# Moving 27 fetched row sets from span 0's picking to span 1's convolution and output projection

### What does this kernel compute?

```python
def peer_ffn(h, wq, keys, u_tab, v_tab):
    q = (h @ wq).reshape(B, S, PEER_HEADS, 2, PEER_HALF)
    s = jnp.einsum('bshcd,hcnd->bshcn', q, keys).astype(jnp.float32)
    top_s, top_i = lax.top_k(s, PEER_TOPK)
    cand = top_s[..., 0, :, None] + top_s[..., 1, None, :]
    cand_s, cand_i = lax.top_k(cand.reshape(B, S, PEER_HEADS, PEER_TOPK * PEER_TOPK), PEER_TOPK)
    ...
    expert = e1 * PEER_NKEYS + e2
    gates = jax.nn.softmax(cand_s, axis=-1).astype(h.dtype)
    ...
    def block(args):
        xt, it, gt = args
        u = jnp.take(u_tab, it, axis=0)
        act = jax.nn.gelu(jnp.einsum('pd,pkd->pk', xt, u)) * gt
        vv = jnp.take(v_tab, it, axis=0)
        return jnp.einsum('pk,pkd->pd', act, vv)
```

### Which lines change?

Span 0's own picking holds 14 row sets in place of 42. Span 1's convolution holds 34 in place of 20, the output projection 27 in place of 14, and the stretch after span 1's picking 11 in place of 10.

```diff
-ROWS = {"norm": 6, "lora": 4, "turn": 4, "low": 8, "head": 28, "conv": 20, "scan": 68,
-        "gate": 4, "w_out": 14, "norm2": 8, "side": 40}
+ROWS = {"norm": 6, "lora": 4, "turn": 4, "low": 8, "head": 28, "conv": 34, "scan": 68,
+        "gate": 4, "w_out": 27, "norm2": 8, "side": 40}
 POINTS = 4
-OWN = [max(0, 3 * (i - POINTS) // 2 + 2) for i in range(HEADS * POINTS)]
+OWN = [max(0, (i - POINTS) // 2 + 1) for i in range(HEADS * POINTS)]
```

### Where does the old version spend its time?

One profiled execution on the slowest core, in us unless ns is written; L12 is line 12 of the kernel. 1 busy time (PEld: TensorE's weight loads), 2 busy tenths in 40 slices (PEclk: granted clock), 3 DMA queues, 4 the chain that ended last, 5 costly groups with the idle time before them and its releaser, 6 DMA issues.

```text
span 3748.7 us, 52712 instructions
## 1 busy us (share of the span) xinstructions
PE 3435.8 (92%) x22838; PEld 2916.8 (78%) x22838; DVE 2644.1 (71%) x3298; ACT 838.4 (22%) x1004; POOL 836.0 (22%) x516
## 2 busy tenths in 40 slices
PE   8999998994799986688999688999999999999998
PEld 6899977884578875644888677888888888888886
DVE  3875644599788459974799767777777777777745
ACT  2552223001023001100001432222222222222233
POOL 0000000122411123232122003333333333433300
PEclk9999999997899998789999999999999999999999
DMA  3432225688777778887788568999999999999854
GB/s 129 147 136 92 82 92 211 253 337 321 291 258 292 282 275 299 290 327 294 297 320 324 227 228 334 377 373 383 378 381 387 394 377 385 389 378 381 346 192 178
DMA packets 177255, 1071.69 MB, mean 286 GB/s; under 512 B 16256, under 2 KB 49152, under 8 KB 49408
## 3 DMA queue, kind: packets, MB, share of 16 engines
q0 software_dynamic: 73728, 536.90, 37.1%
q1 hardware_dynamic: 100992, 514.64, 36.4%
q10 hardware_dynamic: 2304, 16.78, 1.1%
HBM read 1047.29 MB, written 20.97 MB: 285 GB/s over the span
## 4 chain that ended last, share of the span: by engine, by line
PE 59%; DVE 25%; DMA 8%; issue 6%; ACT 2%; POOL 0%; DVEq 0%; SPq 0%; ACTq 0%
PE bank L882 22%; PE bank L638 12%; DVE gath L1264 7%; DVE acc L1270 3%; PE bank L660 3%; DMA gath<-in_peer_v,pick_i 3%; PE bank L908 3%; PE bank L909 3%; PE bank L910 3%; PE bank L634 2%; PE bank L832 2%; PE bank L635 2%; PE bank L636 2%; DMA gath<-in_peer_u,pick_i 2%; DMA h<-in_peer_v 1%
## 5 line engine op out<-in xcount | busy, mean ns | idle before, releaser
L638 PE MATMUL bank<-hT,ring 128*128 128x256 f32 (+1 forms) x3680 | 809.8, 380 | 18.8 <-DVE hT L1359 17.4
L638 PEld LDWEIGHTS bank<-hT,ring 128*128 128x128 f32 x3680 | 694.5, 190 | 123.6 <-DVE hT L1359 18.0
L1770 POOL DMA_INDIRECT gath<-in_peer_u,pick_i x256 | 335.2, 1309 | 1729.6 <-DVE dots L1264 985.2
L1770 POOL DMA_INDIRECT gath<-in_peer_v,pick_i x256 | 500.6, 1956 | 973.0 <-DVE acc L1270 921.9
L1270 DVE SCALAR_TENSOR_TENSOR acc<-gath,gates,acc 128x2048 f32<-128x2048 f32 x256 | 601.1, 2348 | 85.1 <-DMA gath<-in_peer_v,pick_i 77.3
L1264 DVE CUSTOM_DVE_ANT_0 gath<-gath,h 128x2048 f32<-128x2048 f32 x256 | 583.0, 2291 | 60.1 <-DMA gath<-in_peer_u,pick_i 54.1
L882 PE MATMUL bank<-hT,ring 128*128 128x256 f32 x2656 | 582.9, 379 | 7.0 <-DVE S L1725 7.0
L882 PEld LDWEIGHTS bank<-hT,ring 128*128 128x128 f32 x2656 | 502.3, 190 | 81.0 <-DVE S L1725 8.7
L908 PE MATMUL bank<-S_r,yT_r 128*128 128x512 f32 x1024 | 403.8, 394 | 19.7 <-issue 8.4
L910 PE MATMUL bank<-S_r 128*128 128x512 f32 x1024 | 399.6, 390 | 0.0
L882 PE MATMUL bank<-hT,h 128*128 128x256 f32 x1440 | 315.3, 378 | 6.4 <-DVE S L1725 6.4
(11 more groups left out here) (278 smaller groups left out, 4515.4 us busy)
## 6 DMA issues: line engine op xcount, KB each, us to landing
ring<-in_w_in SPq DMA_DIRECT2D x96, 1024.0 KB, 4.8
ring<-in_peer_uT SPq DMA_DIRECT2D x83, 1024.0 KB, 10.5
ring<-in_peer_v SPq DMA_DIRECT2D x77, 1024.0 KB, 7.9
ring<-in_wq SPq DMA_DIRECT2D x64, 1024.0 KB, 6.5
h<-in_peer_v SPq DMA_DIRECT2D x51, 1024.0 KB, 7.3
h<-in_peer_uT SPq DMA_DIRECT2D x45, 1024.0 KB, 11.3
ring<-in_w_out SPq DMA_DIRECT2D x32, 1024.0 KB, 5.1
gate_scr<-yT ACTq DMA_DIRECT2D x16, 1024.0 KB, 3.9
```

The source lines that it names most:

```text
L638: mm = pe.matmul(banks[i % 4][:, 0:n], ring[:, slot, k * P:(k + 1) * P], rhs(k), start=(k == 0), stop=(k == KT - 1))
L1770: pool.indirect_dma_start(gath[:, slot, :], None, A[("peer_u", "peer_v")[table]], bass.IndirectOffsetOnAxis(ap=pick_i[:, b, k:k + 1], axis ...
```

### What were the times without the change?

| | before |
|---|---|
| time, median of three | 3757.82 us (3756.08 to 3760.03) |
| the profiled execution | 3750.52 us, span 3748.7 us |
| TensorE (PE) busy | 3435.8 us, 92% |
| VectorE (DVE) busy | 2644.1 us, 71% |
| ScalarE (ACT) busy | 838.4 us, 22% |
| GpSimd (POOL) busy | 836.0 us, 22% |
| the chain that ended last | PE 59%, DVE 25%, DMA 8%, issue 6%, ACT 2% |
| dot product of one row set | 2.291 us on VectorE, 256 of them |
| gathers of both tables | 73728 packets, 536.90 MB |

### Faster or slower?

Run time stayed within half a per cent, down by 0.36%.

The kernel takes 3744.93 us (median of six runs, 3738.32 to 3748.59) against 3757.71 us (six runs, 3755.29 to 3761.26). The ratio is 0.9964, with a 95% interval of 0.9952 to 0.9977: 13 us faster, where 29 were forecast.

A forecast was written before the change was run, and what follows sets the result against it. The prediction took VectorE to set the pace in span 0's picking. Picking 38 plus clock 2, minus convolution 3, minus output projection 8, made 29 us less: 3729 us, 3712 to 3746 in 8 of 10.

The forecast's parts named there:

- the size of what the picking gives back: Span 0's picking: of TensorE's 57 us gap about 36 to 40 us won, 38 in the sum; some 18 us remain.
- the output projection's price: Span 1's output projection: thirteen more row sets at 3 to 4.5 us each end between 1743 and 1762, adding 8 us.
- the price of the set behind span 1's picking: After span 1's picking: one more row set, for which the prediction's sum has no term.
- The clock: After the gap in span 0's picking: a shorter gap may spare some time at half clock, 2 us or so.
- the convolution: Span 1's convolution: 14 more row sets cost 3 us, with DMA going from 314 to about 370 GB/s.
- VectorE sets the pace in span 0's picking: Span 0's picking: VectorE is 95% busy on picking and row sets while TensorE stands still, a gap of 57.0 us.
- It could end slower, near 3765 us: Output projection sets at 5 us each (26 us late), weight ring starved another 20 us: about 3765 us; slower 0.05.

### Why was the prediction wrong: less than half of the forecast gain came?

The change moves 28 of 42 fetched row sets (a fetch of 1 MB and a dot product of 2.29 us on VectorE each) out of span 0's picking of experts, 14 of them into span 1's convolution, 13 into its output projection and one behind its picking. The forecast was 29 us less; 13 were measured (ratio 0.9964, 0.9952 to 0.9977). **The main cause of the outcome: the wait of TensorE between span 0's last scores and span 1's first transposition fell from 52.1 to 22.5 us, and the 13 sets in the output projection gave 12.8 of these 29.6 us back, because their fetches meet DMA engines that are already full.** In one series of runs the kernel took 3734.8 us with those 13 sets fetching an eighth of their bytes, 3734.9 with them and the one behind the picking left in span 0's picking, and 3745.6, close to the change's own 3744.9, with their dot products cut to an eighth and the fetches whole.

By the stages of the two traces: 29.6 won ahead of span 1, 0.8 more up to the last head of its input projection, 4.0 lost in convolution and scan, 12.8 in the output projection, 4.4 behind the picking: 9.2 us net, inside the interval of the measured ratio (8.6 to 18.0 us). The step that failed most is the size of what the picking gives back, 38 us forecast and 29.6 measured; then the output projection's price, 8 forecast and 12.8 measured, and the price of the set behind span 1's picking, nothing forecast and 4.4 measured. The clock and the convolution were off by about 1 us each.

- *VectorE sets the pace in span 0's picking, and TensorE waits for it.* Right. With 42 sets VectorE was busy for 19 of every 20 us and the wait was there; with 28 it was 31.3 us, with 14 it is 22.5.
- *Of a 57 us gap 36 to 40 are won, since about 18 us of picking must follow the last score.* This step failed by 8.4 us, in both numbers. The 57.0 us of the group were two waits, 52.1 and 4.9 us, and the second, behind the normalization of the second block, does not change; TensorE's last scores ended at 888.4 us, and not at about 884 as the forecast had it for one wait of 57 us. And 22.5 us follow the last score: 20.2 us up to the gates, which the forecast had roughly right, and 2.2 us of the first normalization, which TensorE needs as well and the forecast left out. 52.1 less 22.5 is the 29.6 that was won. (The 2.37 us per set that the forecast took off VectorE, with the read-out, were too much as well: sets back to back start 2.21 us apart, so 28 of them are 62 us and not 66; the sum does not use this.)
- *A shorter gap also spares some time at half clock, 2 us or so.* About 0.8 us at most: up to the last head of span 1's input projection the kernel after was 30.4 us ahead, measured from the first step of span 0's picking, and 29.6 of these are the wait. TensorE's granted clock still falls from full speed (2.4 GHz) towards half (1.2 GHz) once TensorE stands still: 0.70 and 0.59 in the two 20 us windows from 880 us, with TensorE busy for 5.25 and 6.84 us (0.75 and 0.50 before, in the same two).
- *The convolution costs 3 us.* Near in size, 4.0 us with the scan, but partly by luck, as the convolution itself lost nothing: over the 161 us of its matmuls TensorE is busy for 160.95 us before and after, while the DMA rate rose from 275 to 355 GB/s (about 370 were forecast). The loss comes at the changeover to the scan. One added row set stands ahead of VectorE's last steps of the convolution, so that the last product (line 1456) starts 1.6 us after the matmuls' end instead of at once, and five sets instead of four stand between it and VectorE's next step of the scan (line 1525), which starts 17.2 us after the matmuls' end instead of 13.7. With 14 sets moved into the convolution and none into the projection, convolution and scan were 4.3 us longer; with the convolution left as it was, 2.4 us shorter.
- *The output projection costs 8 us, since the 13 sets come every 3 to 4.5 us and end up to 20 us after the old end of the matmuls.* The mechanism was right and the size too small: 12.8 us. The forecast's own bounds put the last set 1 to 20 us late, and its 8 lay below their middle; it also let the old sets end at 1704 us, where the last of them starts (1703.4, it ends at 1705.7). The sets came 3.6 us apart on average (47.3 us for 13, from 1677 to 1724.3), within the forecast range, and the first sums, which follow the last set at once, came 11.1 us later than before, counted from TensorE's restart behind the gating. Another 1.6 us were lost in the normalization behind it, where the next sets' fetches were late too (1.5 us of waiting at one of them). TensorE also waited longer for weights, 4.7 instead of 2.0 us, but that did not count: its last 32 instructions take 14.0 us and end at 1726.0, and the first block's are over some 10 us before that, near 1716 (before, the first sums started 10.2 us ahead of the last matmul's end), while the sums only start at 1724.3.
- *One more set behind span 1's picking.* The forecast priced it at nothing. It stands on VectorE right ahead of what TensorE waits for, and that wait grew from 17.9 to 22.2 us; with 10 sets there it was 17.8. A set of 2.2 us of work cost about 4.3 us, as VectorE also waited 9.1 instead of 7.3 us for fetches there.
- *It could end slower, near 3765 us, if the projection's sets kept to 5 us each and starved the weights.* Part of it happened: about 4.97 us each until 1675 us, and two waits for weights. But the sets came sooner once the weight loads thinned out (28% of the DMA time from 1690 to 1724 us, after 46.9%), and the loss stayed at 12.8 us.

The second half of the way out of the picking did not pay. With 28 sets left there and none added to the output projection the wait was 8.8 us longer than with 14, but the kernel took 3734.9 us, some 10 us less than with 14 there (3744.9, or 3745.6 in the same series with the short dot products).

### What carries over to other kernels?

Before work is moved into a stage, look at what that stage has to spare in each resource the work uses: here VectorE had 36 us to spare in the output projection, but the DMA engines had none until late, and it was the fetch that cost. An idle time that a profile adds up over a group has to be opened into its single waits, and only the part that the moved work can close counts: what must follow the last input (here 22.5 us) remains. Take out only as much as the other engine's pace asks for; the rest buys less (here 20.8 us of TensorE's wait for the first 14 sets and 8.8 for the second 14) and pays full price elsewhere.

### What did the runs show of the hardware?

In the output projection, with weights and row sets being fetched at once, the gathers got a little over half of the DMA time (54.3% against 46.9% from 1640 to 1690 us): a 1 MB row set came about every 4.97 us, 1.049 MB / 4.97 us = 211 GB/s, half of the 422 GB/s over the same stretch. The Trainium skill says under "DMA: Bandwidth & Descriptors" (section "Queues, rings and completion order") that each DMA engine goes round-robin, packet by packet, between the queues that have work; the two shares of this trace, each near half, agree with that. So a fetch that could have come later takes bandwidth from the weights of the running stage: TensorE's waits for weight tiles rose from 2.0 to 4.7 us and were 1.9 us with the 13 sets' fetches cut to an eighth, although only the late row sets decided the end of the stage here.
